# Four slots for modulation tiles in layer 0's feed-forward part, and the third group's weight split moved into the norm

### Which function is being tuned?

```python
def adaln(cvec, w, b, n):
    m = jax.nn.silu(cvec) @ w[:, : n * D_MODEL] + b[: n * D_MODEL]
    return jnp.split(m, n, axis=-1)

# each layer (first block; the second has its own mixer and a SwiGLU)
sh1, sc1, g1, sh2, sc2, g2 = adaln(c, w_mod[l], b_mod[l], 6)
hl = modulate(rms_norm(x_lat, norm1_g[l]), sh1, sc1)
...
x_lat = x_lat + g1 * mixer_merge(pa, o, pc, P, lam_init)
h2 = modulate(rms_norm(x_lat, norm2_g[l]), sh2, sc2)
x_lat = x_lat + g2 * conv_ffn(h2, P)        # (silu(dwconv(h2 @ w_gate)) * (h2 @ w_val)) @ w_down
```

### What was edited?

Two parts. First, the modulation tiles that fall between layer 0's second norm and layer 1's first one go through four slots, laid over the buffer `mix`, which holds the mixer's result and is not read any more by then. GpSimd issues the first four when the norm has begun, and each later one when the tile four back is taken; the two slots of the old ring are loaded at once with the first tiles due after the stretch. Second, at five norms (both of layer 1, the second of layers 0, 2 and 3) the split of the third weight group behind the norm moves: on ScalarE ahead of the norm's root, on VectorE ahead of the reciprocal; before, both stood behind the norm, in the pair.

```diff
 def feed_forward(w, layer):
     w.order.append(("norm", layer, 2))
+    if layer == 0:
+        w.order.append(("mods_wide",))
...
+def wide_mods(order):
+    begin = order.index(("mods_wide",))
+    end = order.index(("norm", 1, 1))
+    taken = [args[0] for name, *args in order[begin:end] if name == "mod"]
+    return taken[0], taken[-1] + 1
...
+def early_splits(layer, which):
+    if (layer, which) == (0, 1) or (which == 1 and layer >= DEPTH) or layer >= 2 * DEPTH:
+        return ()
+    return SPLITS_AT[GI["conv_g" if which == 1 else "gate", layer, 0]]
+def made_early(gi):
+    return GROUPS[gi].key[0:2] != ("conv_g", 0)
...
+    def mod_weights(self, n):
+        first, behind = WIDE
+        if n < EARLY_MODS:
+            return self.early[KT + n]
+        if first <= n < behind:
+            return self.mix.rearrange("p k n -> p (k n)")[:, (n - first) % 4 * SLICE:((n - first) % 4 + 1) * SLICE]
+        return self.modring[n % 2 if n < first else (n - behind + first) % 2][:]
...
 # ScalarE
     def pair(gi, part):
-        for t in SPLITS_AT[gi + part]:
+        for t in () if part == 0 and made_early(gi) else SPLITS_AT[gi + part]:
             split(t)
...
     def norm(layer, which):
         n = 2 * T if layer == 0 or (layer, which) == (1, 1) else T
+        for t in early_splits(layer, which):
+            split(t)
         if (layer, which) != (0, 1):
             root(layer, which, ("x_sums", layer, which))
...
 # VectorE
     def pair(gi, part):
-        product(gi, part)
+        if not made_early(gi):
+            product(gi, part)
...
     # in norm, behind the instructions that make acoef
+        for t in early_splits(layer, which):
+            split(t)
         q.wait_ge(*at("drained", "norm", layer, which))
...
 # GpSimd
     def mod(n):
-        if n >= EARLY_MODS and n + 2 < len(MODS):
+        first, behind = WIDE
+        if n < EARLY_MODS:
+            return
+        if first - 2 <= n < first:
+            then = n + 2 - first + behind
+        elif first <= n < behind:
+            then = n + 4 if n + 4 < behind else None
+        else:
+            then = n + 2 if n + 2 < len(MODS) else None
+        if then is not None:
             q.wait_ge(*at("mod_taken", n))
-            load(n + 2)
+            load(then)
+
+    def mods_wide():
+        q.wait_ge(*at("x_normed", 0, 2, 0))
+        for n in range(4):
+            load(WIDE[0] + n)
```

More of the change, by code:

```diff
@@ L526, in stage_order @@
     return w.order
+def wide_mods(order):
[3 more added lines that the diff above has]
+    return taken[0], taken[-1] + 1
+WIDE = wide_mods(stage_order())
+def early_splits(layer, which):
[4 more added lines that the diff above has]
+    return GROUPS[gi].key[0:2] != ("conv_g", 0)
 class Program:
@@ L1466, in mod @@
         layer, which, k, vectors = MODS[n]
-        w = m.early[KT + n] if n < EARLY_MODS else m.modring[n % 2]
+        w = m.mod_weights(n)
         q.wait_ge(*at("mod_landed", n))
@@ L1916, in gpsimd_program @@
     landed = [Semaphore(prog, f"mod_weights_landed{i}") for i in range(2)]
+    wide = [Semaphore(prog, f"wide_mod_weights_landed{i}") for i in range(4)]
     made = Semaphore(prog, "gpsimd_results")
@@ L1923, in load @@
         src = a["w_modT"][(layer * 6 + which) * KT + k]
-        nc.gpsimd.dma_start(m.modring[n % 2][:], src).then_inc(*landed[n % 2].dma("mod_landed", n))
+        first, behind = WIDE
+        if first <= n < behind:
+            signal = wide[(n - first) % 4]
+        else:
+            signal = landed[n % 2 if n < first else (n - behind + first) % 2]
+        nc.gpsimd.dma_start(m.mod_weights(n), src).then_inc(*signal.dma("mod_landed", n))
     def start():
@@ L1935, in mod @@
     def mod(n):
-        if n >= EARLY_MODS and n + 2 < len(MODS):
-            q.wait_ge(*at("mod_taken", n))
-            load(n + 2)
+        first, behind = WIDE
+        if n < EARLY_MODS:
[4 more added lines that the diff above has]
+            then = n + 4 if n + 4 < behind else None
+        else:
+            then = n + 2 if n + 2 < len(MODS) else None
+        if then is not None:
+            q.wait_ge(*at("mod_taken", n))
+            load(then)
[3 more added lines that the diff above has]
+            load(WIDE[0] + n)
     def row_load():
@@ L1980, in forget_rows @@
         i.then_inc(*made.inc("cmask", layer, hd))
-    stages = dict(start=start, mod=mod, row_load=row_load, qk_root=qk_root, qk_rot=qk_rot, hid_split=hid_split, tile_raw=tile_raw,
+    stages = dict(start=start, mod=mod, mods_wide=mods_wide, row_load=row_load, qk_root=qk_root, qk_rot=qk_rot, hid_split=hid_split, tile_raw=tile_raw,
                   forget_rows=forget_rows)
```

### What did one profiled run look like?

One profiled execution on the slowest core, in us unless ns is written; L12 is line 12 of the kernel. 1 busy time (PEld: TensorE's weight loads), 2 busy tenths in 40 slices (PEclk: granted clock), 3 DMA queues, 4 the chain that ended last, 5 costly groups with the idle time before them and its releaser, 6 DMA issues.

```text
span 2167.8 us, 30651 instructions
## 1 busy us (share of the span) xinstructions
PE 1974.4 (91%) x12320; PEld 1729.8 (80%) x12320; DVE 1528.6 (71%) x2744; ACT 906.8 (42%) x1516; POOL 282.8 (13%) x342
## 2 busy tenths in 40 slices
PE   6987578999999879878999999999999999999998
PEld 6765456887788668668999888879999888879998
DVE  6898769976687788978876468656556468656555
ACT  2425432432233143635454445635444445535443
POOL 2110000221122102001210110001210110001210
PEclk9999768999999989978999999999999999999999
DMA  8332114446665643355855342244545343334543
GB/s 339 112 131 81 66 61 163 157 180 225 246 239 208 230 170 137 115 184 193 282 196 194 122 146 108 100 153 168 194 181 182 122 148 115 103 141 156 194 162 131
DMA packets 70494, 354.29 MB, mean 163 GB/s; under 512 B 7504, under 2 KB 11984, under 8 KB 48080
## 3 DMA queue, kind: packets, MB, share of 16 engines
q1 hardware_dynamic: 44864, 259.51, 33.2%
q0 software_dynamic: 25488, 92.81, 12.0%
HBM read 351.24 MB, written 1.05 MB: 163 GB/s over the span
## 4 chain that ended last, share of the span: by engine, by line
PE 67%; DVE 21%; DMA 6%; ACT 2%; issue 2%; SPq 1%; POOL 0%; DVEq 0%; ACTq 0%
PE psum L848 18%; PE psum L850 16%; PE psum L849 16%; DVE sb_mod_scratch L1472 6%; DMA sb_modring<-w_modT 5%; PE psum L908 3%; PE psum L892 3%; DVE r_ring L1444 3%; DVE sb_tmp L1571 1%; PE psum L1062 1%; PE psum L1079 1%; DVE sb_tmp L1516 1%; DVE sb_cols L1670 1%; DMA sb_h_lo<-w_modT 1%; DVE r_h_lo L1506 1%
## 5 line engine op out<-in xcount | busy, mean ns | idle before, releaser
L848 PE MATMUL psum<-r_h_hi,sb_hi 128*128 128x256 f32 (+1 forms) x2512 | 790.1, 315 | 17.4 <-DVE r_ring L1444 16.7
L850 PE MATMUL psum<-r_h_hi,r_ring 128*128 128x256 f32 (+1 forms) x2512 | 770.1, 307 | 0.0
L1102 ACT ACTIVATE sb_hi<-sb_ring 128x1024 fp32r<-128x1024 f32 (+3 forms) x490 | 477.4, 977 | 668.2 <-PE psum L850 605.2
L849 PE MATMUL psum<-r_h_lo,sb_hi 128*128 128x256 f32 (+1 forms) x2384 | 726.5, 305 | 0.0
L1444 DVE TENSOR_TENSOR r_ring<-sb_ring,sb_hi 128x1024 fp32r<-128x1024 f32 (+3 forms) x490 | 550.7, 1127 | 243.5 <-ACT sb_hi L1102 243.3
L848 PEld LDWEIGHTS psum<-r_h_hi,sb_hi 128*128 128x128 f32 x2512 | 477.7, 190 | 77.4 <-DVE r_ring L1444 24.9
L850 PEld LDWEIGHTS psum<-r_h_hi,r_ring 128*128 128x128 f32 x2512 | 477.5, 190 | 24.6
L849 PEld LDWEIGHTS psum<-r_h_lo,sb_hi 128*128 128x128 f32 x2384 | 453.6, 190 | 21.3
L1472 DVE SCALAR_TENSOR_TENSOR sb_mod_scratch<-sb_modring,sb_crow 128x1024 f32<-128x1024 f32 x224 | 297.1, 1327 | 75.3 <-DMA sb_modring<-w_modT 64.7
L848 PE MATMUL psum<-r_arena,sb_hi 128*128 128x256 f32 (+1 forms) x704 | 220.8, 314 | 22.2 <-DVE r_ring L1444 22.2
L850 PE MATMUL psum<-r_arena,r_ring 128*128 128x256 f32 (+1 forms) x704 | 219.4, 312 | 0.0
(11 more groups left out here) (251 smaller groups left out, 2255.5 us busy)
## 6 DMA issues: line engine op xcount, KB each, us to landing
sb_ring<-w_stream SPq DMA_DIRECT2D x174, 1024.0 KB, 4.8
sb_modring<-w_modT POOLq DMA_DIRECT2D x176, 512.0 KB, 4.0
sb_ring<-w_stream SPq DMA_DIRECT2D x64, 704.0 KB, 4.0
sb_arena<-w_mod SPq DMA_DIRECT2D x8, 512.0 KB, 11.5
sb_ring<-w_stream SPq DMA_DIRECT2D x4, 912.0 KB, 4.5
sb_ring<-w_stream SPq DMA_DIRECT2D x6, 512.0 KB, 3.7
sb_ring<-w_stream SPq DMA_DIRECT2D x4, 768.0 KB, 4.1
sb_ring<-w_stream SPq DMA_DIRECT2D x4, 640.0 KB, 3.8
```

The lines of the kernel that those rows point to most:

```text
L848: mm(m.now[:, 0:n], hi[:, k, :], z_hi, start=begin, stop=False)
L849: mm(m.now[:, 0:n], hi[:, k, :], z_lo, start=False, stop=False)
L850: i = mm(m.now[:, 0:n], lo[:, k, :], z_hi, start=False, stop=end)
L1102: act(m.high(grp), m.weights(grp)[0], ACT.Copy).then_inc(*highs.inc("hi", t))
```

### How fast was the old version?

| | |
|---|---|
| time, median of 3 runs | 2169.98 us (2169.27 to 2174.53) |
| profiled execution: its time, its span | 2169.13 us, 2167.8 us |
| TensorE matmul busy | 1974.4 us (91%) |
| VectorE busy | 1528.6 us (71%) |
| ScalarE busy | 906.8 us (42%) |
| GpSimd busy | 282.8 us (13%) |
| mean DMA rate | 163 GB/s |
| VectorE idle before modulation tiles, for their DMA, whole span | 64.7 us |

### What happened to the run time?

Run time went down by 1.3%.

| | before | after |
|---|---|---|
| time, median of 5 runs each, side by side | 2171.73 us (2169.27 to 2174.53) | 2141.61 us (2137.9 to 2144.65) |
| ratio | | 0.9866, 95% interval 0.9847 to 0.9885 |
| span of the profiled execution | 2167.8 us | 2141.0 us |
| TensorE matmul busy | 1974.4 us (91%) | 1966.4 us (92%) |
| VectorE busy | 1528.6 us | 1531.1 us |

The account below looks back on a forecast made before the run. TensorE was taken to set the end almost everywhere, except in layer 0's down products, where it waits for VectorE's low parts, held up by modulation tiles. 2170 less 18, 1.5 and 1 gave 2149.5 us, range 2143 to 2158.

Parts of the forecast that it names:

- the price put on TensorE's restarts after a wait: Down products of layer 0: matmuls no longer restarting after a wait gain 1 to 2 us, 1.5 in the sum.
- the 22.1 us of waits: Two stretches of down products: TensorE's idle 9.3 and 12.8 us can be removed; 18 counted gained, a few waits stay.
- the split moved into five norms: Third group's split leaves the queues behind the norm, going ahead of square root and reciprocal: 1 us gained over five norms.
- the table load held the root back as forecast: Short norms: the split now precedes the table load, so the root may wait some 0.5 us longer.
- The forecast's strongest way to no gain: Four transfers share engines with weights; 22 us waits stay, norms lose 0.5 us each: about 2172.5 us; within 0.3%, chance 0.06.

### Why was the prediction wrong?

The direction and the mechanism held: TensorE's waits for split weights in the down products came from modulation tiles that had not landed, and more slots removed them. The size was too small: the forecast took 20.5 us off 2170 us, 30.1 us were measured between the medians, and 2141.6 us lies 1.4 us below the forecast range of 2143 to 2158. The step that failed is the price put on TensorE's restarts after a wait, 1.5 us for what measured 7.6 us; beside it, four of the 22.1 us of waits were kept that all went. The kernel before varies, too: 19 later executions of it had a median of 2165.96 us, and the four slots alone took 23.4 us less than that, in place of 30.1 us.

**The main cause.** In the down products two modulation tiles are taken in three beats, and four beats are a pair of products, together 33 matmuls, 7.73 us at 0.234 us each; so a beat is 1.93 us. A slot of n then has n times 2.9 us from one take to the next: 5.8 us with two, 8.7 with three, 11.6 with four. Of that the take itself is 1.3 us, and the landing had a median of 4.9 us in the first stretch with two slots and 5.7 us with three: two slots do not hold it, three do. VectorE walks its list in order, so while it stood at a tile, the low parts of the next weights stood behind it, and then TensorE. In the trace of the kernel before, VectorE waited 46.2 us for tiles in the two stretches and TensorE 22.1 us for VectorE. With three slots, all else the same, TensorE waited 0 us there and the kernel took 2142.96 us; with four, 0 us and 2141.61 us; with two slots laid in the same new buffer, 2169.78 us, against 2165.96 us for the kernel before beside it. "Double-buffer for performance: Overlap DMA with compute" says the Trainium skill (Trainium Kernel Development and Optimization, Best Practices). The same runs show that a second buffer does not suffice here and a third does.

**Of the 22.1 us of TensorE's waits the forecast counted 18 as gained: all 22.1 us went.** It let a few waits stay because VectorE's work in the second stretch (52.8 us) came close to TensorE's (61.2 us). But the splits run two groups ahead of the products, and that lead takes up delays: with three slots VectorE still waited 19.3 us from 495 to 752 us and TensorE not at all, though the tightest low part was done only 0.3 us before its first matmul. Part of this miss hangs on the trace that was read: over the same matmuls TensorE waited 15.4 us in the trace with the moved split alone and 18.2 us in the one with two slots in the new buffer. Against those traces 18 us would have been about right or too much, so that figure is as much a matter of the execution as of the reason given for it.

**For matmuls that no longer restart after a wait the forecast put 1 to 2 us; this was the larger miss: it was 7.6 us.** That is the 29.7 us by which the two stretches shrank, less the 22.1 us of idle time. It does not hang on the trace: the two others with two slots lost 7.7 and 7.0 us beyond their waits. The page before had a sign of it, a granted clock of 0.97 and 0.95 in the two stretches and 1.00 between them. In the trace of the kernel before, VectorE waits 5.15 us for a tile, then makes the low part, and TensorE starts after 4.27 us of idle time (timeline: start, us, instruction, idle before and its releaser):

```profile
554.49 1.22 DVE L1472 SCALAR_TENSOR_TENSOR sb_mod_scratch<-sb_modring,sb_crow 128x1024 f32<-128x1024 f32 x1 [5.15 <-DMA sb_modring<-w_modT]
...
555.64 0.95 DVE L1444 TENSOR_TENSOR r_ring<-sb_ring,sb_hi 128x768 fp32r<-128x768 f32 x1
...
556.64 0.80 PE L848 MATMUL psum<-r_arena,sb_hi 128*128 128x512 f32 x1 [4.27 <-DVE r_ring L1444]
...
557.66 0.63 PE L850 MATMUL psum<-r_arena,r_ring 128*128 128x512 f32 x1
...
558.09 0.63 PE L848 MATMUL psum<-r_arena,sb_hi 128*128 128x512 f32 x1
```

The same place of that kernel, cut at the wait and where the granted clock changes (the clock is the third figure from the end):

```profile
540.00:551.90 11.90, 11.63 (x50) 9.02 (x49) 6.79 (x12) 2.32 (x3) 1.61 (x3) 1.00 0.64 220
551.90:556.20 4.30, 0.47 (x3) 0.04 (x1) 1.72 (x3) 0.84 (x1) 0.19 (x1) 1.00 0.85 336
556.20:559.60 3.40, 2.96 (x7) 2.38 (x8) 2.56 (x6) 0.00 (x0) 0.89 (x2) 0.50 0.63 222
559.60:571.00 11.40, 11.40 (x50) 9.15 (x50) 9.13 (x15) 2.57 (x3) 2.15 (x4) 1.00 0.72 255
```

After 4.3 us in which TensorE all but stood, 3.4 us are granted 0.50, the 1.2 GHz level. Its matmuls start 0.43 us apart there, as the last two lines of the timeline show, against 0.234 us around. The two stretches held three such pieces before, 10.2 us in all, and by the starts of their matmuls they cost 4.4 us; after the change they hold none. The Trainium skill (TensorE: Matmul & The Clock Gate, Terms) puts the loss at about the throttled time times one less the granted share, which gives an estimate of 5.1 us. The trace shows less, since the pace at half clock was 1.8 times that around it and not twice, and since TensorE was still waiting for 0.4 us of the first piece.

The other 3.2 us lie around the twelve waits, about 0.26 us each. A matmul is shown busy for 0.39 us although the next one starts 0.234 us behind it, so 0.16 us of every wait is counted as work; and the second matmul behind a wait starts 0.34 us after the first in place of 0.234 us. Over the whole span the mean granted clock stayed 0.952: at half clock TensorE spent 210.3 us before and 208.4 us after, all but the 10.2 us of before outside these stretches.

**The forecast took the split moved into five norms as 1 us gained; it is not a gain.** With it alone, and two slots as before, the kernel ran at 1.0005 of the kernel before (0.9988 to 1.0021). At layer 2's second norm the table load held the root back as forecast, by about 0.4 us. At layer 0's it was VectorE's part of the split, which the forecast had not priced. VectorE takes a modulation tile and the coefficients first, and the split then stands between the square root and the reciprocal. The changed kernel:

```profile
369.01 0.27 ACT L1163 ACTIVATE sb_root_x<-psum,sb_const 128x4 f32<-128x4 f32 x1 [5.77 <-PE psum L831]
...
369.86 1.22 DVE L1480 TENSOR_TENSOR r_ring<-sb_ring,sb_hi 128x1024 fp32r<-128x1024 f32 x1
...
371.00 0.17 DVE L1537 RECIPROCAL sb_root_x<-sb_root_x 128x4 f32<-128x4 f32 x1
...
371.22 2.08 PE L838 MATMUL psum<-sb_const,sb_root_x 128*128 128x128 f32 x8 [2.25 <-DVE sb_root_x L1537]
```

and with the four slots alone, the split behind the norm again:

```profile
369.71 0.26 ACT L1161 ACTIVATE sb_root_x<-psum,sb_const 128x4 f32<-128x4 f32 x1 [11.47 <-PE psum L829]
...
370.56 0.17 DVE L1535 RECIPROCAL sb_root_x<-sb_root_x 128x4 f32<-128x4 f32 x1
...
370.78 2.07 PE L836 MATMUL psum<-sb_const,sb_root_x 128*128 128x128 f32 x8 [1.11 <-DVE sb_root_x L1535]
```

TensorE waits 2.25 us for the reciprocal in place of 1.11 us. From this norm's eight matmuls of sums to 150 matmuls behind them, the four traced kernels with the split in the norm took 44.60 to 44.62 us, the two without it 43.48 and 43.50 us: 1.1 us lost. At the other four norms the whole change came out between 1.1 us faster and 0.8 us slower, and the four kernels with the split differ among themselves by 0.6 to 1.6 us there, so nothing more can be read from them. What the split might give back later was not isolated.

**The forecast's strongest way to no gain** (more transfers in flight share the DMA engines with the weights, land later, and the waits stay) was half right: with four slots the median landing in the first stretch went from 4.9 to 6.0 us. But a slot then had 11.6 us from take to take.

### What carries over to other kernels?

Work out for a prefetch ring what time a slot has from one take to the next (slots times the mean distance of takes) and hold it against the take plus the landing under load; where it falls short, one slot more may give all there is to get, even though every transfer then lands later. A stall of an engine that walks its list in order costs the next engine only what exceeds the lead between them, so read the gain at the last engine, and add to its idle time what the matmuls around the waits and at half clock cost: here 7.6 us on 22.1. Work put "into a wait" is free only if it is done before the wait ends on that engine: 1.22 us of VectorE ahead of a reciprocal cost 1.1 us.

### What did the runs show of the hardware?

Behind a wait of TensorE of 4.3 us the granted clock was 0.50 for 3.4 us, although matmuls were running again in all but the first 0.4 us of it; 128x512 matmuls started 0.43 us apart there, against 0.234 us at full clock. Such a piece came three times in the two stretches before, each beginning within 1.1 us of the end, before or after it, of one of the three longest waits (4.7, 4.0 and 3.8 us from one matmul's start to the next); a wait of 3.1 us had none. The stretches without waits ran at 1.00 throughout. The DMA engines carried modulation tiles and weights at 302 GB/s with a share of 0.87, against 248 GB/s and 0.69 with two slots, while the median landing of a 512 KB tile rose only from 4.9 to 6.0 us.
